# Three query panels of the expert layers multiply the x that has no token factor yet

## What was changed

The mixer's last stage now also forms, block by block as x is finished, x times the channel's gain, without the token's factor, split into a high part (ScalarE) and a low part (VectorE), with the shift as two extra columns (258 columns in all). Panels 0 to 2 of "sel" multiply these. VectorE multiplies a product by the token's factor, ScalarE adds the shift's part, which is the product's column 256, and writes the query. Panel 3 is the first that takes the normalised blocks. The ten fillers in the expert layer go; the products of panel 0 stand around the sums of squares and the spread in their place. GpSimd's wait for the low parts of "sel" panels 2 and 3 becomes the ordinary one, since no pair of panels is interleaved there.

```diff
+UNSCALED = 3
+TE = T + 2
+UNSCALED_AT = {2: (0, 1, 2), 3: (3,), 4: (4,), 5: (5,), 6: (6,), 7: (7,)}
...
-PAIRS_IN_ORDER = ("conv_in", "conv_out", "sel0", "mla_in", "mla_out", "sel1")
+PAIRS_IN_ORDER = ("conv_in", "conv_out", "mla_in", "mla_out")
...
+        unscaled = [nc.alloc_sbuf_tensor_at(f"unscaled_x_{n}", [P, KB, TE], F32R, offset=shared_from + i * KB * TE * 4)
+                    for i, n in enumerate(("hi", "lo"))]
...
+        q_by_rstd = [arena[:, 2304 + i * T:2304 + (i + 1) * T] for i in range(UNSCALED)]
+        q_bias = [arena[:, 4096 + i:4097 + i] for i in range(UNSCALED)]
...
+            def first_normalised_panel(l, stage, j, nth, bank):
+
+                hi_slot, lo_slot, _, n = ring(stage, j)
+                count = KB * (2 * l + 1)
+                pe.wait_ge(pan_read[l], nth)
+                pe.wait_ge(hi_done, n)
+                block = lambda k: slice(k * P, (k + 1) * P)
+                for k in range(KB):
+                    pe.wait_ge(norm_hi, count + k + 1)
+                    pe.matmul(bank[:, 0:T], w_hi[:, hi_slot, block(k)], norm_act[0][k], start=(k == 0), stop=False)
+                pe.wait_ge(lo_done, n + RAW)
+                for k in range(KB):
+                    pe.matmul(bank[:, 0:T], w_lo[:, lo_slot, block(k)], norm_act[0][k], start=False, stop=False)
+                for k in range(KB):
+                    pe.wait_ge(norm_ready, count + k + 1)
+                    mm = pe.matmul(bank[:, 0:T], w_hi[:, hi_slot, block(k)], norm_act[1][k], start=False, stop=(k == KB - 1))
+                mm.then_inc(pan_done, 1)
...
             def peer(l):
-                busy(SC[0], 4)
-                block_square_sum(2 * l + 2)
-                busy(SC[0], 2)
-                spread_rstd(2 * l + 2)
-                busy(SC[0], 4)
-                pe.wait_ge(s_key, 16 * (l + 1))
+                def unscaled_products(i, w, x, blocks, last=False):
+
+                    weights, slot = (w_hi, w_lo)[w], ring(f"sel{l}", i)[w]
+                    for k in blocks:
+                        if i == 0:
+                            pe.wait_ge((un_hi, un_lo)[x], KB * l + k + 1)
+                        mm = pe.matmul(PAN[i % 2][:, 0:TE], weights[:, slot, k * P:(k + 1) * P], unscaled[x][:, k, :],
+                                       start=(w + x + k == 0), stop=(last and k == blocks[-1]))
+                    if last:
+                        mm.then_inc(pan_done, 1)
+
+                def unscaled_panel(i):
+
+                    n, early, late = ring(f"sel{l}", i)[3], range(KB - 2), range(KB - 2, KB)
+                    pe.wait_ge(hi_done, n)
+                    if i < 2:
+                        pe.wait_ge(evac[("conv_out", "mla_out")[l]], KB + i + 1)
+                    else:
+                        pe.wait_ge(pan_read[l], i + 1)
+                    if i == 0:
+                        unscaled_products(i, 0, 0, early)
+                        unscaled_products(i, 0, 1, early)
+                        block_square_sum(2 * l + 2)
+                        unscaled_products(i, 0, 0, late[:1])
+                        pe.wait_ge(lo_done, n + RAW)
+                        unscaled_products(i, 1, 0, early)
+                        spread_rstd(2 * l + 2)
+                        unscaled_products(i, 0, 1, late[:1])
+                        unscaled_products(i, 1, 0, late[:1])
+                        unscaled_products(i, 0, 0, late[1:])
+                        unscaled_products(i, 0, 1, late[1:])
+                        unscaled_products(i, 1, 0, late[1:], last=True)
+                    else:
+                        unscaled_products(i, 0, 0, range(KB))
+                        unscaled_products(i, 0, 1, range(KB))
+                        pe.wait_ge(lo_done, n + RAW)
+                        unscaled_products(i, 1, 0, range(KB), last=True)
+
                 def scores(i, h, p):
 
                     pe.wait_ge(pan_read[l], i + 3)
@@ -734,10 +796,14 @@
                     mm.then_inc(sc_done, 1)
 
                 for i, (kind, n) in enumerate(SEARCH):
-                    if i == 0:
-                        first_pair(norm_hi, norm_ready, KB * (2 * l + 1), lambda p: wait_u(l, f"sel{l}", p, 0, 0, p + 1))
-                    if i > 1:
+                    if i < UNSCALED:
+                        unscaled_panel(i)
+                    elif i == UNSCALED:
+                        first_normalised_panel(l, f"sel{l}", i, i + 1, PAN[i % 2])
+                    else:
                         u_panel(l, f"sel{l}", i, i + 1, PAN[i % 2])
+                    if i == 1:
+                        pe.wait_ge(s_key, 16 * (l + 1))
                     if i and SEARCH[i - 1][0] == "q":
                         scores(i - 1, *divmod(SEARCH[i - 1][1], 2))
...
                     nc.scalar.activation(sq[:, c], xT[:, c], ACT.Square).then_inc(sq_block, 1)
+                    for k in UNSCALED_AT.get(i, ()):
+                        if k == 0:
+                            act.wait_ge(gains_ready, l + 1)
+                            nc.scalar.copy(unscaled[0][:, :, T:TE],
+                                           mod[:, l * 48 + 24:l * 48 + 32].unsqueeze(2).broadcast_to([P, KB, TE - T]))
+                        nc.scalar.activation(unscaled[0][:, k, 0:T], xT[:, k * T:(k + 1) * T], ACT.Copy,
+                                             scale=gain[:, k:k + 1]).then_inc(un_hi, 1)
...
                 act.sem_inc(pan_read[l], 2)
-                normalise(2 * l + 2, l, 3)
-                warm(ACT.Gelu)
                 for i, (kind, n) in enumerate(SEARCH):
                     split_hi(f"sel{l}", i + HI_LEAD)
+                    if i < UNSCALED:
+                        if i == 0:
+                            normalise(2 * l + 2, l, 3, range(2))
+                        act.wait_ge(q_scaled, UNSCALED * l + i + 1)
+                        nc.scalar.activation(q_sb[:, n % 2, :], q_by_rstd[i], ACT.Identity, bias=q_bias[i]).then_inc(pan_read[l], 1)
+                        if i == 0:
+                            normalise(2 * l + 2, l, 3, range(2, KB))
+                            warm(ACT.Gelu)
+                        continue
...
-                i.then_inc(sq_summed, 1)
+                        if j == KB - 2:
+                            i.then_inc(sq_summed, 1)
+                    for k in UNSCALED_AT.get(j, ()):
+                        dve.wait_ge(un_hi, KB * l + k + 1)
+                        if k == 0:
+                            sh = mod[:, l * 48 + 24:l * 48 + 32].unsqueeze(2).broadcast_to([P, KB, TE - T])
+                            dve.tensor_tensor(unscaled[1][:, :, T:TE], sh, unscaled[0][:, :, T:TE].bitcast(F32), ALU.subtract)
+                        dve.scalar_tensor_tensor(out=unscaled[1][:, k, 0:T], in0=xT[:, k * T:(k + 1) * T],
+                                                 scalar=gain[:, k:k + 1], in1=unscaled[0][:, k, 0:T].bitcast(F32),
+                                                 op0=ALU.mult, op1=ALU.subtract).then_inc(un_lo, 1)
...
             def peer(l):
+                def query_by_rstd(i):
+
+                    wait_product(f"sel{l}", i)
+                    dve.tensor_copy(q_bias[i], PAN[i % 2][:, T:T + 1])
+                    dve.tensor_tensor(q_by_rstd[i], PAN[i % 2][:, 0:T], rstd[:, T:2 * T], ALU.mult).then_inc(q_scaled, 1)
+
                 inverse_rms(2 * l + 2)
-                scale_x(2 * l + 2)
+                scale_x(2 * l + 2, range(2))
+                dve.tensor_copy(rstd[:, T:2 * T], STAT[:, T:2 * T])
+                dve.drain()
+                query_by_rstd(0)
+                scale_x(2 * l + 2, range(2, KB))
+                query_by_rstd(1)
                 normalised_lo(2 * l + 2, l, 3)
+                query_by_rstd(2)
                 select(l)
                 experts(l)
```

More of the change, by code:

```diff
@@ L153, in program @@
         gh_t = sb("gh_t", [P, T * DUP], F16)
+        shared_from = (nc.sbuf_base + 31) // 32 * 32
         gl_t = sb("gl_t", [P, T * DUP], F16)
@@ L293, in program @@
         x_ready = sem("x_ready")
+        gains_ready = sem("channel_gains_ready")
+        un_hi = sem("unscaled_hi_ready")
+        un_lo = sem("unscaled_lo_ready")
+        q_scaled = sem("queries_by_rstd_ready")
         sq_ready = sem("squares_ready")
@@ L1049, in rms_of, with normalise @@
                                      ).then_inc(rms_ready, 1)
-            def normalise(n, l, s0):
-                for k in range(KB):
+            def normalise(n, l, s0, blocks=range(KB)):
+                for k in blocks:
                     act.wait_ge(scaled, KB * (n - 1) + k + 1)
@@ L1064, in conv_high, with residual_panels @@
                 nc.scalar.copy(conv_act[0][k], conv_ps[k]).then_inc(conv_hi, 1)
-            def residual_panels(stage, after):
+            def residual_panels(stage, after, l):
                 warm(ACT.Sqrt)
@@ L1266, in _ @@
                 conv_high(k)
-            residual_panels("conv_out", "sel0")
+            residual_panels("conv_out", "sel0", 0)
```

(7 more changed lines are left out.)

## The program it belongs to

```
def modulate(x, g, shift, scale):
    return rms_norm(x, g) * (1 + scale[:, None, :]) + shift[:, None, :]
...
x = x + g1[:, None, :] * y                        # y: the token mixer's result
h = modulate(x, ch_norm[i], sh2, sc2)
...
q = (xc @ w_q).reshape(C, PEER_HEADS, 2, PEER_HALF)      # xc: h
s = jnp.einsum("chpd,hpnd->chpn", q, subkeys)
top_s, top_i = lax.top_k(s, PEER_TOPK)
```

## The kernel as it stood

| what | value |
|---|---|
| device time, median of 3 runs (lowest, highest) | 1881.94 us (1876.82, 1886.25) |
| span of the profiled execution (its own device time is not listed apart) | 1878.6 us |
| TensorE busy, share of the span | 1856.1 us, 99% |
| VectorE, ScalarE, GpSimd busy | 77%, 53%, 55% |
| chain of work that ended last: TensorE, VectorE, DMA, ScalarE, issue | 93%, 3%, 1%, 1%, 1% |
| layer 0: last group of the mixer's last product starts; first query matmul starts | 129.75 us; 135.01 us |
| layer 0: block 3 is added to x on VectorE, which was not idle before it; block 4 | 119.39 us; 121.79 us after 1.01 us idle |
| layer 1: the same two as in layer 0's first row | 1066.19 us; 1071.93 us |
| layer 1, filler matmuls between the two (start, duration, count) | 1067.15, 1.09 us, 4; 1069.32, 0.70 us, 2; 1070.48, 1.17 us, 4 |
| layer 1, sums of squares on TensorE, then the factor's spread (start) | 1068.43 us; 1070.01 us |
| layer 1, panel 3 of "sel": first matmul, last group of eight | 1082.07 us; 1084.06 us |
| layer 1, low part of a panel on GpSimd | 2.36 to 2.40 us; two in 6.19 us beside VectorE |

### One profiled run, no edit

The page is one execution under the profiler, slowest core; times in us unless marked ns, Lnnn a source line. Parts: engine busy times, 40 slices in busy tenths (PEclk is TensorE's granted clock), DMA queues, the critical chain, the costliest instruction groups (busy, mean ns, idle before and its releaser), DMA issues.

```text
span 1878.6 us, 37381 instructions
## 1 busy us (share of the span) xinstructions
PE 1856.1 (99%) x12427; PEld 1646.2 (88%) x12427; DVE 1449.9 (77%) x2801; ACT 998.4 (53%) x1578; POOL 1034.2 (55%) x508
## 2 busy tenths in 40 slices
PE   8999999999999999999999999999999999999998
PEld 7999998888888888887789999988888888888887
DVE  6757998899878977797765489977886678666866
ACT  4354565555555555554465645555555555555553
POOL 3877557767776676100063575677787777771000
PEclk8999999999999999999998999999999999999999
DMA  8987657889888988787632576567787778777764
GB/s 345 362 270 252 209 135 185 231 225 247 236 235 231 278 229 242 245 282 233 228 112 85 173 243 191 137 157 183 184 204 184 192 189 219 189 190 213 228 191 140
DMA packets 222024, 399.45 MB, mean 213 GB/s; under 512 B 84192, under 2 KB 131680, under 8 KB 221536
## 3 DMA queue, kind: packets, MB, share of 16 engines
q1 hardware_dynamic: 137856, 383.21, 63.1%
q0 software_dynamic: 55296, 0.22, 7.3%
q10 hardware_dynamic: 28768, 14.68, 2.7%
HBM read 382.11 MB, written 15.93 MB: 212 GB/s over the span
## 4 chain that ended last, share of the span: by engine, by line
PE 93%; DVE 3%; DMA 1%; ACT 1%; issue 1%; POOL 0%; DVEq 0%; SPq 0%; ACTq 0%; POOLq 0%
PE bank L685 36%; PE bank L670 18%; PE bank L675 9%; PE bank L649 6%; PE bank L654 6%; PE bank L650 6%; PE bank L716 1%; PE bank L704 1%; PE bank L732 1%; PE bank L529 1%; DVE w_lo L1451 1%; PE bank L509 1%; DMA raw<-in_v_panels 1%; PE bank L511 1%; PE bank L510 1%
## 5 line engine op out<-in xcount | busy, mean ns | idle before, releaser
L1421 POOL DMA_INDIRECT gates_of_tile<-g_t,place x384 | 754.4, 1964 | 321.3 <-DMA gates_of_tile<-g_t,place 145.7
L1029 ACT CAST w_hi<-raw 128x1024 fp32r<-128x1024 f32 (+1 forms) x603 | 630.2, 1046 | 346.9 <-DMA raw<-in_v_panels 124.6
L1451 DVE TENSOR_TENSOR w_lo<-raw,w_hi 128x1024 fp32r<-128x1024 f32 x488 | 597.1, 1224 | 230.7 <-PE bank L685 107.4
L670 PE MATMUL bank<-act_two,w_hi 128*128 128x512 f32 x1536 | 379.3, 389 | 0.0
L1390 POOL TENSOR_TENSOR w_lo<-raw,w_hi 128x1024 fp32r<-128x1024 f32 (+2 forms) x115 | 272.8, 2376 | 145.5 <-PE bank L530 57.3
L670 PEld LDWEIGHTS bank<-act_two,w_hi 128*128 128x128 f32 x1536 | 288.3, 188 | 59.8
L685 PE MATMUL bank<-w_hi,wt_hi 128*128 128x512 f32 x1024 | 324.2, 397 | 3.7 <-DVE w_lo L1451 2.5
L685 PE MATMUL bank<-w_lo,wt_hi 128*128 128x512 f32 x1024 | 317.8, 391 | 0.0
L685 PE MATMUL bank<-w_hi,wt_lo 128*128 128x512 f32 x1024 | 317.0, 390 | 0.0
L649 PE MATMUL bank<-act_two,w_hi 128*128 128x256 f32 x984 | 246.3, 288 | 0.0
L650 PE MATMUL bank<-act_two,w_hi 128*128 128x256 f32 x984 | 241.2, 283 | 0.0
(11 more groups left out here) (260 smaller groups left out, 1908.9 us busy)
## 6 DMA issues: line engine op xcount, KB each, us to landing
raw<-in_u_panels SPq DMA_DIRECT2D x256, 512.0 KB
raw<-in_v_panels SPq DMA_DIRECT2D x256, 512.0 KB
raw<-in_panels SPq DMA_DIRECT2D x81, 512.0 KB
ada<-in_ada_rows SPq DMA_DIRECT2D x56, 512.0 KB
arena<-in_ada_rows SPq DMA_DIRECT2D x40, 512.0 KB, 6.8
gates_of_tile<-zero ACTq DMA_DIRECT2D x2, 4096.0 KB, 21.6
arena<-gates_of_tile SPq DMA_DIRECT2D x32, 256.0 KB
gates_of_tile<-g_t,place POOLq DMA_INDIRECT x384
```

Of the source, the lines that this page charges most:

```text
L670: pe.matmul(bank[:, 0:2 * T], w_hi[:, hi_slot, w], act_two[:, :, a], start=(k == 0), stop=False, skip_group_check=True)
L1029: nc.scalar.copy(w_hi[:, slot, 0:width], raw[:, slot, 0:width]).then_inc(hi_done, 1)
L1421: pool.indirect_dma_start(grid, bass.IndirectOffsetOnAxis(place[:, n:n + 1], 0), kept[:, n:n + 1], None, compute_op=ALU.add).then_inc(adde ...
L1451: dve.tensor_tensor(w_lo[:, lo_slot, 0:width], raw[:, slot, 0:width], w_hi[:, slot, 0:width].bitcast(F32), ALU.subtract).then_inc(lo_done, 1)
```

## On the chip

New time over old: 1.0078, so slower.

The kernel became slower: 1894.67 us (median of 4 runs, 1889.90 to 1895.40) against 1879.38 us before, a ratio of 1.0078 with a 95% interval of 1.0047 to 1.0109. The profiled execution, 1889.90 us with a span of 1888.1 us, is the fastest of the four, so the trace shows 9.5 us of span where the medians differ by 15.3.

A forecast was written before the change was run, and what follows sets the result against it. The prediction took TensorE to be bound by a chain across engines, not by its own work. Gains of 2.9 us in layer 1 and 2.5 us in layer 0 sum to 5.4 us, giving 1876.5 us, range 1871 to 1882.

The forecast's parts named there:

- What bounds the stretch, and what can be had: Mixer's last product to first query product: a chain across engines binds TensorE; at most 4.2 us a layer can be had.
- The forming of the unscaled x in the mixer's last stage: Layer 0 only: VectorE, already late at the three low parts, may hold one panel 0.4 us, leaving 2.5 us gained.
- The eight scalings and the eight low parts cost 3.22 and 3.25 us as before: VectorE, layer 1: these costs stay unchanged, but three queries' products with the factor are threaded between them.
- Query 1's scores make TensorE wait 1.3 us: Layer 1: query 1 is ready at 1078.7 us, so its scores make TensorE wait some 1.3 us.
- From there on TensorE is dense: After the gains of both layers, 5.4 us in sum, TensorE is dense and passes them to the end.
- The strongest other way: Queries 1 and 2 come some 5 us later a layer, VectorE and GpSimd slowing each other: 1886 us; over 0.5% slower, 0.04.
- the gap: TensorE, layer 1: 4.9 us between the mixer's last product and first query product, 3.6 of it filler and waits.

## Review

### Why the prediction was wrong

The change was to gain 5.4 us and lost 15.3 us instead. The main cause of this 0.78% is that VectorE operations that read two tensors of SBUF stood still until a GpSimd operation that also reads SBUF had ended. The change adds eight of them (the low parts of the unscaled x) to the last stage of each mixer, where GpSimd splits a panel for 2.4 us out of every 2.9, and moves eight others (the low parts of the normalised x) under GpSimd's splits. With the unscaled low part reading x (and the shift) from a copy in PSUM and nothing else changed, the ratio fell from 1.0078 to 1.0021. With the low part of the normalised x left out as well (zeros from PSUM in its place), it fell to 0.9977. Forming the unscaled parts alone, in the kernel before, gave 1.0043.

Point by point:

- **What bounds the stretch, and what can be had** (a chain across engines, 4.9 us between the mixer's last product and the first query product, at most 4.2 us a layer, or 4.3 by the rows, about 2.9 of it kept in layer 1): the changed kernel kept none of it, but a kernel freed of both collisions (unscaled low part read from PSUM, normalised low part left out) bears it out. There the third scores came 14.99 us after the first unscaled matmul. The prediction had its panel 3 end 15.0 us after the mixer's last product, and the kernel before needed 18.0 us from there to the same scores. That whole kernel gained 0.23% (0.08 to 0.39), 4.3 us, where 5.4 were forecast; as it also leaves out 0.5 us of work a layer on VectorE, the agreement is not a test of each term.
- **The forming of the unscaled x in the mixer's last stage**: this step failed first. It had no term for it in layer 1 and 0.4 us for one panel in layer 0. VectorE had room by busy time: 0.9 us of work in a panel's 2.9, and 0.48 more. But five of the eight operations in layer 1 took 1.38 to 2.62 us beside GpSimd, the last addition to x came at 1074.93 although its product had been issued out by 1072.04, and by the sums of squares layer 1 had lost 4.2 us.
- **"The eight scalings and the eight low parts cost 3.22 and 3.25 us as before"**: the scalings did (3.3 us, with a split beside them); they read the factor from PSUM. The low parts took 6.78 us: this term, too, failed. Before the change GpSimd had nothing to split until halfway through them, and then its split waited for the rest of them. With the change panels finish earlier against the low parts: one of GpSimd's splits runs when they begin, and the next begins among them, and the fifth, behind it, takes 2.61 us.
- **Query 1's scores make TensorE wait 1.3 us**: 0.80 us. The wait that mattered was for the third scores, 2.67 us: query 2 and the search of the first two queries' scores stand behind the low parts on VectorE. The prediction had no wait there.
- **"From there on TensorE is dense"**: it was not, and behind some of these waits the clock fell. In layer 1 the six microseconds from 1092 ran at 0.51 of 2.4 GHz, and one panel lost 2.7 us more. With fillers in the waits the ratio was 1.0046 (1.0028 to 1.0064) against 1.0078 (1.0047 to 1.0109), some 6 us, a size that the overlap of the two intervals leaves open; the rest of the loss stayed.
- **The strongest other way** (VectorE and GpSimd slow each other, 5 us a layer, 1886 us): the right mechanism, but placed only behind the gap, at queries 1 and 2, and too small: 1886 us lies 0.2% above the 1881.94 us known then, and a loss over 0.5%, which is what came, had 4 chances in 100. The sign was in the trace before: two splits of GpSimd, the first of which began while VectorE formed low parts, took 6.19 us and not 4.8.

### What to carry to other kernels

Before an operation is put on VectorE "because it has room", look at what GpSimd does in that stretch and count how many SBUF tensors the new operation reads: with two, beside a GpSimd operation that reads SBUF, price it at what is left of that operation. One input in PSUM takes it out of the collision; here a ScalarE copy of 0.37 us a block did that. A change that lets one engine start earlier also moves the work that it releases, so check what that work will run beside.

### What the runs showed of the hardware

- **VectorE's wait lasts to the end of GpSimd's operation.** An operation of 0.48 us on VectorE took 2.49, 1.58 and 2.24 us, each time ending 0.28 to 0.29 us after GpSimd's, whatever its start. VectorE operations with one SBUF and one PSUM input, of like size, ran in 0.42 to 0.49 us inside such splits. The Trainium skill, in "SBUF — State Buffer", section "Who interferes with whom", says that a VectorE instruction with two SBUF inputs contends with a GpSimd instruction that reads SBUF, and one with at most one SBUF input outside the two-port modes does not, and that the order of issue decides who waits. The traces agree in the first two by these numbers. As to order, whichever began second did wait, but not equally long. In the kernel before, a split that began during the fifth of eight low parts took 3.82 us and ended 2.27 us after the eighth. In the changed kernel a split that began during the fourth (1085.69) took 2.49 us, and the fifth low part waited for it. Why VectorE's next operations went ahead in the one case and not in the other is not shown.
- **A wait of some 2.3 to 2.7 us can cost the clock, but need not.** Behind 2.27 us of idle TensorE in layer 0 the granted clock was 0.55 in the window from 138 to 140 us; behind 2.34 us in layer 1 it stayed at 1.00. Behind 2.67 us it fell to 0.51 in the changed kernel's layer 1, and stayed at 1.00 in the same place with the unscaled low part read from PSUM; in layer 0 of that run it was 0.50 from 147.5 to 150.5 us, behind a wait of 2.67 us again. That the falls differ between executions would fit the changed kernel's mean clock, 0.991 in the profiled run of 1889.90 us and 0.987 in the three runs of 1894 to 1895 us; their traces weren't taken, so it is argued and not shown.
